# First loads ahead of the branch, and the first u by row scaling and TensorE transposes

## What was changed

The constant block is gone. Its loads, the first 512 rows of x and the first four pieces of w_in are issued by SyncE ahead of the branch, into a tensor `arena` and into WW; `arena` lives through all stages, and many tensors of the three stages become views of it. The role makes the first u from token-major x: square, power, a scaled copy by rows to bf16 (xn), eight transposes for each 128 rows on TensorE, and a copy from PSUM to uT[0]. The later superblocks keep the old way. Masks are read from the constants in place. The barriers in the branch are taken out, and the FFN stage is issued without a block of its own; its semaphores belong to the whole program, and the last stores are waited for after the branch.

```diff
+        arena = SB(root, "arena", [128, 15872], BF16)
...
+        def view(c0, n, dt=BF16):
+            v = arena[:, c0:c0 + n]
+            return v if dt == BF16 else v.bitcast(dt)
+
+        cst_f = view(14336, 1536, F32).rearrange("p (a n) -> p a n", a=6)
+        cqT = [view(2048 * i, 2048).rearrange("p (h n) -> p h n", h=4) for i in range(3)]
+        sqk = view(6144, 4096).rearrange("p (h n) -> p h n", h=8)
+        xTq = [view(10240 + 2048 * i, 2048, F32).rearrange("p (a n) -> p a n", a=2) for i in range(2)]
+        stgK = [view(2048 * i, 2048, F32) for i in range(4)]
+        ident_f, ones_f, tri_f = cst_f[:, 0, :], cst_f[:, 1, :], cst_f[:, 2, :]
         x_tok = [WW[:, 8192 + 2048 * i:10240 + 2048 * i].bitcast(F32) for i in range(4)]
-        x_fm = [WW[:, 4096 + 2048 * i:6144 + 2048 * i].bitcast(F32).rearrange("p (a n) -> p a n", a=2) for i in range(2)]
         s_xtok = sems(root, "xtok0 xtok1 xtok2 xtok3")
-        s_xfm = sems(root, "xfm0 xfm1")
+        s_xq = pair(root, "xq")
+        s_kl = sems(root, "wl0 wl1 wl2 wl3")
+        s_cst, s_sml = sems(root, "cst sml")
+        s_last = pair(root, "last")
...
-        with ExitStack() as st:
-            cst_f = SB(st, "cst_f", [128, 6, 128])
-            s_cst, s_sml, s_nexp = sems(st, "cst sml nexp")
-            with nc.Block() as block:
-                def sp_const(e):
-                    e.dma_start(out=cst_f[:], in_=cst).then_inc(s_cst, 16)
-                    e.dma_start(out=smallt[:], in_=small).then_inc(s_sml, 16)
-                    for i in range(4):
-                        e.dma_start(out=x_tok[i], in_=xs[i * 128:(i + 1) * 128, :]).then_inc(s_xtok[i], 16)
-
-                def dve_const(e):
-                    e.wait_ge(s_cst, 16)
-                    e.wait_ge(s_sml, 16)
-                    e.tensor_copy(out=ident_f[:], in_=cst_f[:, 0, :])
-                    e.tensor_copy(out=ones_f[:], in_=cst_f[:, 1, :])
-                    e.tensor_scalar(out=qg8, in0=qg, scalar1=0.125, scalar2=None, op0=ALU.mult)
-                    e.wait_ge(s_nexp, 1)
-                    e.tensor_scalar(out=nexpA, in0=nexpA, scalar1=-1.0, scalar2=None, op0=ALU.mult)
-
-                def act_const(e):
-                    e.wait_ge(s_sml, 16)
-                    e.activation(out=nexpA, in_=alog, func=AF.Exp).then_inc(s_nexp, 1)
-
-                def pool_const(e):
-                    e.wait_ge(s_cst, 16)
-                    e.tensor_copy(out=ident_bf[:], in_=cst_f[:, 0, :])
-                    e.tensor_copy(out=ones_bf[:], in_=cst_f[:, 1, :])
-                    e.tensor_copy(out=blk_bf[:], in_=cst_f[:, 3, :])
-
-                block.sync(sp_const)
-                block.vector(dve_const)
-                block.scalar(act_const)
-                block.gpsimd(pool_const)
+        def first_loads(e):
+            e.dma_start(out=cst_f, in_=cst).then_inc(s_cst, 16)
+            e.dma_start(out=smallt[:], in_=small).then_inc(s_sml, 16)
+            for i in range(4):
+                e.dma_start(out=x_tok[i], in_=xs[i * 128:(i + 1) * 128, :]).then_inc(s_xtok[i], 16)
+            for i in range(4):
+                e.dma_start(out=stgK[i].rearrange("p (a n) -> p a n", a=2), in_=w_in[256 * i:256 * i + 256, 2048:2560].rearrange("(a p) n -> p a n", p=128)).then_inc(s_kl[i], 16)
+
+        first_loads(nc.sync)
...
+                xn = [uT[1][:].rearrange("p a n -> p (a n)")[:, 1024 * t:1024 * t + 1024] for t in range(4)]
+                xb = [b[:, 0:512].bitcast(BF16) for b in (ps[4], b5, b6, ps[2])]
...
+                    def first_u(t):
+                        e.wait_ge(s_xn, t + 1)
+                        if t == 0:
+                            e.wait_ge(s_cc, 1)
+                        for kt in range(8):
+                            m = e.transpose(out=xb[t][:, kt * 128:(kt + 1) * 128], in_=xn[t][:, kt * 128:(kt + 1) * 128], identity=ident_bf[:])
+                        m.then_inc(s_xT, 1)
+
+                    for t in range(4):
+                        first_u(t)
...
+                    def first_u(t):
+                        e.wait_ge(s_xr, t + 1)
+                        e.activation(out=xn[t], in_=x_tok[t], func=AF.Copy, scale=xr[:, t:t + 1]).then_inc(s_xn, 1)
...
+                    e.wait_ge(s_sml, 16)
+                    e.activation(out=nexpA, in_=alog, func=AF.Exp).then_inc(s_nexp, 1)
+                    square_x(0)
+                    for t in range(1, 4):
+                        square_x(t)
+                        first_u(t - 1)
+                    first_u(3)
...
-                    def first_u(i):
-                        if i < 2:
-                            x_ = x_fm[i]
-                            e.wait_ge(s_xfm[i], 16)
-                        else:
-                            x_ = xTq[i % 2][:]
-                            e.wait_ge(s_xq[i % 2], 16)
-                        e.wait_ge(s_b7, B7["rb", 0] + 1)
-                        e.tensor_tensor(out=uT[0][:, 2 * i:2 * i + 2, :], in0=x_, in1=rbc[:].unsqueeze(1).to_broadcast([128, 2, 512]),
-                                        op=ALU.mult).then_inc(s_u, 1)
+                    def first_u(t):
+                        e.wait_ge(s_xT, t + 1)
+                        e.tensor_copy(out=uT[0][:, :, t * 128:(t + 1) * 128], in_=xb[t].rearrange("p (k n) -> p k n", k=8)).then_inc(s_u, 1)
...
+                    def first_scale(t):
+                        e.wait_ge(s_sx, t + 1)
+                        e.tensor_scalar(out=xms[:, t:t + 1], in0=xss[:, t:t + 1], scalar1=1.0 / D, scalar2=EPS, op0=ALU.mult, op1=ALU.add).then_inc(s_xm, 1)
+                        e.wait_ge(s_xm, t + 1)
+                        e.tensor_tensor(out=xr[:, t:t + 1], in0=xms[:, t:t + 1], in1=mhalf[:, 0:1], op=ALU.pow).then_inc(s_xr, 1)
...
+                    e.wait_ge(s_cst, 16)
+                    e.tensor_copy(out=ident_bf[:], in_=ident_f)
+                    e.tensor_copy(out=ones_bf[:], in_=ones_f)
+                    e.tensor_copy(out=blk_bf[:], in_=cst_f[:, 3, :]).then_inc(s_cc, 1)
+                    e.wait_ge(s_cc, 1)
+                    e.wait_ge(s_sml, 16)
+                    for t in range(4):
+                        first_scale(t)
+                        if t < 2:
+                            taps(t)
...
-                    for i in range(2):
-                        e.dma_start(out=x_fm[i], in_=xsT[256 * i:256 * i + 256, 0:512].rearrange("(a p) n -> p a n", p=128)).then_inc(s_xfm[i], 16)
-                    load_part(2)
-                    load_part(3)
                     for i in range(4):
-                        first_weight(i)
-                    for i in range(4):
-                        e.wait_ge(s_sx, i + 1)
+                        e.wait_ge(s_xn, i + 1)
                         e.dma_start(out=x_tok[i], in_=xs[512 + i * 128:640 + i * 128, :]).then_inc(s_xtok[i], 16)
...
-                    for tt in range(TT):
-                        e.wait_ge(s_ost[tt], 16 * nown)
-
-                with nc.Block() as block:
-                    block.tensor(pe_ffn)
-                    block.scalar(act_ffn)
-                    block.vector(dve_ffn)
-                    block.gpsimd(pool_ffn)
-                    block.sync(sp_ffn)
+
+                pe_ffn(nc.tensor)
+                act_ffn(nc.scalar)
+                dve_ffn(nc.vector)
+                pool_ffn(nc.gpsimd)
+                sp_ffn(nc.sync)
...
         with nc.If(who < 2):
-            nc.all_engine_barrier()
             with nc.If(who == 0):
-                nc.all_engine_barrier()
                 role(*ROLES[0])
             with nc.Else():
-                nc.all_engine_barrier()
                 role(*ROLES[1])
-            nc.all_engine_barrier()
         with nc.Else():
-            nc.all_engine_barrier()
             with nc.If(who == 2):
-                nc.all_engine_barrier()
                 role(*ROLES[2])
             with nc.Else():
-                nc.all_engine_barrier()
                 role(*ROLES[3])
-            nc.all_engine_barrier()
+        for tt in range(TT):
+            nc.sync.wait_ge(s_last[tt], 16)
```

More of the change, by code:

```diff
@@ L187, in role @@
                 xtok = SB(s1, "xtok", [128, D])
-                xTq = [SB(s1, f"xTq{i}", [128, 2, 512]) for i in range(2)]
                 xss = SB(s1, "xss", [128, 4])
@@ L233, in role @@
                 orc = SB(s1, "orc", [128, 4])
[L235 to L238, removed]
+                stg = stgK
+                s_wk, s_wc, s_abl, s_mk, s_ms, s_dgw, s_nexp, s_cc = sems(s1, "wk wc abl mk ms dgw nexp cc")
                 s_xt = sems(s1, "xt")[0]
-                s_xq = pair(s1, "xq")
                 s_us = sems(s1, "us")[0]
@@ L267, in role @@
                         B7["kv", t_ - 5] = len(B7)
-                    if t_ % 4 == 1 and 0 <= t_ // 4 + 1 < NSB:
+                    if t_ % 4 == 1 and 0 < t_ // 4 + 1 < NSB:
                         B7["rb", t_ // 4 + 1] = len(B7)
@@ L605, in pe_deep @@
                                 pre(hs - 5, st)
```

(92 more changed lines are left out.)

94 lines of the change are left out of this document (42 added, 52 removed).

## The program it belongs to

```python
u   = rms_norm(h, mix_norm_gain)          # x rows of 1024
p   = u @ w_in                            # q|k|v of attention, q|k|v, gate, decay, beta of DeltaNet
A   = chunked_rel_attention(...)          # own chunk of 64 and 8 before it
dq, dk, dv = split(causal_short_conv(p_dn, w))        # 4 taps, SiLU
B   = rms_norm(gated_delta_rule(l2(dq), l2(dk), dv, g, beta)) * silu(gate)
h   = h + concat[rms_norm(A), B] @ w_out
h   = h + square(relu(rms_norm(h) @ w_ff1)) @ w_ff2
```

## Where the time went without the edit

| | |
|---|---|
| median of 3 | 1617.95 us (1617.57 to 1680.98) |
| the profiled execution | 1616.01 us, span of its slowest core (3) 1614.5 us |
| other cores' spans | 1491.3 to 1609.9 us |
| granted TensorE clock, core 3 | 0.957 |
| busy: PE, DVE, ACT, POOL | 1405.2, 746.5, 825.2, 817.3 us |
| the DMA queues moved | 165.92 MB, 103 GB/s |

### One profiled run, no edit

The page is one execution under the profiler, slowest core; times in us unless marked ns, Lnnn a source line. Parts: engine busy times, 40 slices in busy tenths (PEclk is TensorE's granted clock), DMA queues, the critical chain, the costliest instruction groups (busy, mean ns, idle before and its releaser), DMA issues. The chain is left out here.

```text
span 1614.5 us, 47280 instructions; the slowest of 8 cores (1491.3 to 1614.5 us)
## 1 busy us (share of the span) xinstructions
PE 1405.2 (87%) x17288; PEld 851.4 (53%) x17288; DVE 746.5 (46%) x1437; ACT 825.2 (51%) x1522; POOL 817.3 (51%) x1094
## 2 busy tenths in 40 slices
PE   0578999999999999999999864888887799999998
PEld 0235555655555556556555553334443586677563
DVE  1336666766666666656556787223244301000101
ACT  2445666666766667666556665545545342242220
POOL 2654677556775666756544342986421362243230
PEclk9998999999999999999999885999998899999999
DMA  6734332223322233323020230565668602012101
GB/s 189 237 117 119 94 100 87 67 81 94 97 91 67 81 94 119 94 67 120 16 66 2 79 86 23 180 205 153 198 209 270 216 24 79 14 67 79 53 15 65
DMA packets 56980, 165.92 MB, mean 103 GB/s; under 512 B 6048, under 2 KB 6304, under 8 KB 55712
## 3 DMA queue, kind: packets, MB, share of 16 engines
q1 hardware_dynamic: 56736, 162.70, 32.3%
HBM read 145.90 MB, written 16.78 MB: 101 GB/s over the span
## 5 line engine op out<-in xcount | busy, mean ns | idle before, releaser
L579 PE MATMUL ps<-uA,WW 128*128 128x512 bf16 x1120 | 289.9, 390 | 17.6 <-ACT WW L689 17.6
L1883 POOL TENSOR_TENSOR aT<-rz 128x256 bf16<-128x256 f32 x192 | 119.1, 623 | 182.4 <-ACT rz L1831 182.0
L579 PEld LDWEIGHTS ps<-uA,WW 128*128 128x128 bf16 x1120 | 108.0, 100 | 136.8 <-issue 33.3
L593 PE MATMUL ps<-prw,dgw 128*128 128x512 bf16 x560 | 149.4, 390 | 17.7 <-ACT prw L739 16.8
L633 ACT ACTIVATE ABt<-ps 128x1024 bf16<-128x1024 f32 x128 | 130.7, 1021 | 53.4 <-PE ps L389 39.8
L748 ACT ACTIVATE thb<-ps 128x512 f32<-128x512 f32 x152 | 90.7, 596 | 128.6 <-PE ps L593 128.3
L739 ACT ACTIVATE prw<-ps 128x512 bf16<-128x512 f32 x140 | 83.4, 596 | 116.0 <-PE ps L579 115.4
L1050 POOL TENSOR_TENSOR uA<-xTq,rbc 128x1024 bf16<-128x1024 f32 x60 | 141.3, 2355 | 0.0
L1831 ACT ACTIVATE rz<-ps 128x256 f32<-128x256 f32 x192 | 73.3, 384 | 115.7 <-PE ps L1778 107.8
L784 DVE TENSOR_TENSOR XY<-ps,XY 128x512 bf16<-128x512 f32 x160 | 109.8, 686 | 26.2 <-PE ps L417 25.0
L1000 POOL TENSOR_TENSOR KV<-KV,sc 128x512 bf16<-128x512 bf16 x64 | 66.5, 1039 | 84.5 <-DVE KV L804 84.5
(11 more groups left out here) (277 smaller groups left out, 3613.9 us busy)
## 6 DMA issues: line engine op xcount, KB each, us to landing
xTq<-xsT SPq DMA_DIRECT2D x62, 512.0 KB, 4.0
stgA<-w_ff SPq DMA_DIRECT2D x58, 512.0 KB, 5.2
xtok<-xs SPq DMA_DIRECT2D x56, 512.0 KB, 3.7
cqT<-w_in SPq DMA_DIRECT2D x15, 512.0 KB, 5.4
xTq<-w_in SPq DMA_DIRECT2D x12, 512.0 KB, 4.4
xres<-xs SPq DMA_DIRECT2D x12, 512.0 KB, 6.5
out<-xres SPq DMA_DIRECT2D x12, 512.0 KB, 5.7
hr<-out SPq DMA_DIRECT2D x12, 512.0 KB, 4.2
```

The source lines that it names most:

```text
L579: m = e.matmul(bank[:, 0:512], lhsT=Wc(kt, c0, c0 + 128), rhs=U[:, kt, :], start=(kt == 0), stop=(kt == 7))
L593: m = e.matmul(ps[q % 2][:, 0:512], lhsT=dgw[:, p, j, :], rhs=prw[:, p, j:j + 512], start=(j == 0), stop=(j == 3))
L1883: e.tensor_tensor(out=aT[ob % 2][:, ft, :], in0=rz[z % 2][:], in1=rz[z % 2][:], op=ALU.mult).then_inc(s_aT, 1)
```

## On the chip

Faster: a run takes 1.4% less time than it did.

The changed kernel takes 1595.0 us (1593.34 to 1595.6), against 1617.57 and 1617.95 us of the kernel before on the same chip: a ratio of 0.9858 (0.9834 to 0.9881). Timed again on another chip, beside runs of the kernel before with a median of 1609.5 us, the ratio was 0.9896 (0.9857 to 0.9936).

A forecast was written before the change was run, and what follows sets the result against it. The prediction took a serial head to bound the kernel: role start at 12 to 13 us plus some 17 us on ScalarE puts TensorE's first projection near 29, about 21 us earlier, giving 1597 us (range 1588 to 1607).

The forecast's parts named there:

- What bounds it: Head before TensorE's first projection at 50.06 us: a serial stretch; what it gives up moves the end by about as much.
- The start of the role: Branch into the role: ScalarE's first work there at 12 to 13 us instead of 21.84.
- strongest rival: At the branch: code fetches queue behind early loads, role starts no earlier, transposes add; about 1622 us, no separate chance given.
- The chain on ScalarE: In the role's head: table load, squares, scaled copies partly waiting for GpSimd's power, and weight copies, some 17 us together.
- The first projection: End of the head: TensorE's first useful work near 29 us instead of 50, about 21 us earlier.
- What the early loads of w_in bring: Ahead of the branch: 2.1 MB more of loads issued there, so the first 4.5 MB should be in by 18 to 20 us.
- What follows is unchanged: Everything after the head: claimed to stay the same, apart from a microsecond or two here and there.
- The small terms: Behind the head: GpSimd's tap conversions could return a microsecond or two, barriers dropped around the last stage as much again.

## Looking back

### Why the prediction came close on the time and missed on three of its steps

**The main cause.** The kernel became faster because its serial head, up to the first projection, became shorter: on the slowest core the first projection started at 36.4 us instead of 50.1, and time in the head reaches the end one for one. Two kernels on one chip show it: with twelve useless operations put into ScalarE's chain the first projection came at 53.3 us and the ratio to the kernel before was 1.0003; with the w_in loads moved back into the role, which left the head as short as in the changed kernel, it came at 36.5 us and the ratio was 0.9903. So 16.8 us of head cost 0.0100 of the time, 16 us, within some 6 us either way. Two parts of the change share the gain. Making the first u from x that is already there keeps 2 MB of transposed x out of the DMA queue; with the old path alone put back the first projection started at 46.6 and 42.7 us on the two cores of the slowest role, and the ratio to the kernel before was 0.9952 instead of some 0.990 (of the 10.2 us on core 3, 4.5 were a later entry into the role, which that edit does not explain). Taking the barriers out of the branch is the other: with them alone put back it started at 40.0 us, 3.6 later, and the ratio was 0.9939. Its interval (0.9921 to 0.9957) touches that of the kernel with the short head on the same chip (0.9868 to 0.9939), so this share rests on the traces more than on the time.

**What bounds it: right.** The prediction took the head as a serial stretch whose length moves the end by as much. The kernel delayed by twelve useless ScalarE operations shows it.

**The start of the role: optimistic.** It put ScalarE's first work in the role at 12 to 13 us instead of 21.8. It came at 16.3 and 18.7 us on the two cores of the slowest role, and between 15.8 and 23.1 in five executions without barriers. Core 0, whose code comes first in the branch, was in at 5.0 us, held there only by the load of its constants:

```profile
4.96 1.28 ACT L746 ACT_TABLE_LOAD   x1 [4.96 <-DMA smallt<-small]
```

So barriers are not the whole of the branch: without any, the last role is still entered 11 us after the first. Between 5 and 16.3 us the instruction queues of core 3 moved ten packets, those of core 0 none:

```profile
q14 instruction: 9, 0.07, 2.4%
q8 instruction: 1, 0.02, 0.6%
```

The Trainium skill, in "Runtime: NRT & Kernel Launch", section "Instruction fetch mechanics", states that a taken branch to a page outside the fetch window stalls until that page has been fetched by DMA; these packets agree with it, and so does the order of the starts (core 0 first, cores 1 and 2 at 8.9 and 12.4, core 3 last), but no run here isolated what the fetches cost. The prediction's strongest rival, that code fetches queue behind the early loads, did not come about: the role was entered earlier than before, not as late, and with 2 MB fewer loads ahead of the branch core 3 entered at 18.1 us and core 7 at 17.6, no earlier than with them.

**The chain on ScalarE: right in its parts, short by a wait.** 17 us were summed from table load, squares, scaled copies and weight copies. The changed kernel took 20.1 us, of which 3.89 were a wait for GpSimd's power, itself late by 2.19 us with nothing to wait for in the profile. In a second execution of the changed kernel, in which that wait was 0.47 us, core 3 took 16.7 us from its first work (17.7) to the first projection (34.4).

**The first projection: the term that missed.** 29 us were forecast, 21 earlier than before, and that 21 was the whole of the forecast gain; 36.4 were measured, 13.7 earlier. The two misses above are the difference: 3 to 4 us of role start, and some 3 to 4 of GpSimd's wait, which the prediction took to be hidden but for the length of the operation.

**What the early loads of w_in bring: wrong.** The prediction counted on 4.5 MB being in by 18 to 20 us, and they were (the queue ran full until 18 us). But with the w_in loads back in the role the first projection started at 36.5 us, where it stands without that, and the ratio was 0.9903, not to be told from 0.9896. ScalarE wants the first piece only 10 us after it enters the role, and it had arrived by then. What had held up the weight copies was not their own loads alone (5.37 us of waiting before) but the square of an x tile of the next superblock, placed between them in ScalarE's order: it waited 5.27 us before the change, nothing after it, and 8.34 us when the transposed x was put back ahead of it in the queue. The prediction had read this second wait in the trace and dropped the 2 MB ahead of it, but put its weight on the loads moved forward.

**"What follows is unchanged": right for the work, not for the time.** The rest of the first stage took 829.8 us instead of 836.5 in the two profiles. The same matmuls ran at a granted clock of 0.99 instead of 0.98. The traces' clock records put core 3 at half speed for 34.1 us of this stretch before and 17.1 after. In the six executions that have such records for core 3 here (before, changed twice, barriers back, head undone, delayed), the length of the stretch less half of its half-speed time is 819.4 to 821.4 us: it is the same work, and all but 2 us of its spread is clock. Nothing shows that the change earned the better clock. Two cores with the same role in one execution of the changed kernel took 827.2 us at 0.99 and 835.6 at 0.98; and the profiled execution of the kernel before was one at a low clock, 0.957 on core 3, where 29 undisturbed runs of it on the other two chips had 0.962 on average and seven runs of the changed kernel 0.963. So it was luck that on the first chip the clock added to the gain and hid that the head gave two thirds of what was forecast; on another chip the ratio was 0.9896, some 17 us.

**The small terms.** The FFN stage without a block of its own brought nothing: from the last matmul of the output projection to the first of the FFN 4.5 us passed before (1265.3 to 1269.8) and 4.6 after (1244.3 to 1248.9). Behind the last FFN matmul the span went on for 5.1 us before and 4.0 after. What GpSimd's conversions of the taps gave back, a microsecond or two by the prediction, was not measured apart.

**What stays open.** With all parts of the head undone the kernel is still 0.0034 (5.5 us, 3.5 to 7.2) faster than before, and its head only some 2 to 3 us shorter. The delayed kernel says the same: its first projection came 3 to 5 us later than before, and its time was the same. About 1 us is the end (4.0 us behind the last FFN matmul instead of 5.1); the other 2 or so were not traced to a part of the change. Why kernels that differ only inside the role enter it at 16 or at 23 us stays open too, and so does what sets when the clock falls.

### What to carry to other kernels

A serial head is worth its full length, and its parts overlap: before moving a load earlier, find which wait ends last, and look at what stands ahead of it both in the DMA queue and in the engine's own order. Here 2 MB that nobody loads any more were worth more than 2 MB loaded 14 us sooner. When engines enter code without a barrier, each arrives at its own time, so the chain should hop between engines as late as it can. And a gain of one per cent needs the granted clock of the unchanged stretch beside it, since that alone moved 8 us here.

### What was not expected of the hardware

- Entering the role without barriers depends on the place of its code and on the kernel: 5.0 us on core 0, 16.3 on core 3 in the changed kernel, but 20.8 and 23.1 on core 3 in two kernels that differ from it only inside the role; cores 3 and 7 agreed to 0.3 us in each of these two.
- One role in one execution: 775.18 us of matmul time on core 7 and 761.59 on core 3 for the same 11738 matmuls.
